# TensorE's expert loop opens with an empty turn, and the last router products stand between its size tests

### What does this kernel compute?

```python
u = rms_norm(x) @ w_in
h = x + concat(short_conv(u), rwkv7(u)) @ w_out
xn = rms_norm(h)
logits = xn @ router_w + router_b              # 32 experts
top_vals, top_idx = top_k(logits, 4)
gates = softmax(top_vals)
for e in range(32):                            # the tokens that chose e
    g = xs[e] @ gu_w[e] + gu_b[e]              # 1024 -> 2048
    glu, lin = min(g[:, 0::2], 7), clip(g[:, 1::2], -7, 7)
    act = glu * sigmoid(1.702 * glu) * (lin + 1)
    y[tokens of e] += gate * (act @ dn_w[e] + dn_b[e])
out = rms_norm(h + y)
```

### What was edited?

TensorE's loop of the first round takes 33 turns. Turn 0 has no expert: its size number is index 0 of `size_i`, which is 0, so none of the four blocks is taken. In it the last logits, ranks and older list products stand ahead of the first size test, the last list product and the warming products between the first and the second test, and the transposes of the first expert's tokens at the end. The tree of tests becomes four tests in a row. Turns 1 to 32 take the experts; a remainder gives the expert's number. The down products stand behind a test of the turn. The later rounds get the tests in a row too. No product is added or left out, and the other engines' code is as before.

```diff
@@ -2674,13 +2674,17 @@
             transposes(TT - 1)
             ranks(TT - 2)
             logit_parts(TT - 1)
-            sum_logits(TT - 1)
-            first_list(TT - 3)
-            first_list(TT - 2)
-            ranks(TT - 1)
-            first_list(TT - 1).then_inc(s_rank, 1)
-            for _ in range(WARM):
-                nc.tensor.matmul(ps[:, 3, :], ident, cst[:, 0:HALF], start=True, stop=True)
+
+            def last_logits():
+                sum_logits(TT - 1)
+                first_list(TT - 3)
+                first_list(TT - 2)
+                ranks(TT - 1)
+
+            def last_list():
+                first_list(TT - 1).then_inc(s_rank, 1)
+                for _ in range(WARM):
+                    nc.tensor.matmul(ps[:, 3, :], ident, cst[:, 0:HALF], start=True, stop=True)
 
             def gate_half(h, m, size):
 
@@ -2779,21 +2783,10 @@
                         last = nc.tensor.transpose(ps[:, 7, k * P:(k + 1) * P], xg2[:, k * P:(k + 1) * P], ident)
                     last.then_inc(s_xt, 1)
 
-            def gate_product(need, n, m):
-                def body(size):
+            def gate_of_size(k, need, n, m):
+                with pe.If(need == k + 1):
                     with pe.Fori(0, 2) as j:
-                        gate_half(2 * n + j, m + 1, size)
-
-                with pe.If(need < 3):
-                    with pe.If(need < 2):
-                        body(SIZES[0])
-                    with pe.Else():
-                        body(SIZES[1])
-                with pe.Else():
-                    with pe.If(need < 4):
-                        body(SIZES[2])
-                    with pe.Else():
-                        body(SIZES[3])
+                        gate_half(2 * n + j, m + 1, SIZES[k])
 
             def down_product(size, n, m, r):
                 o, q = five(n, r), summed(n, r)
@@ -2807,38 +2800,52 @@
                     no_rest()
                 down_third(n, m + 1, q, o)
 
+            def size_at(r, e):
+                return pe.value_load(size_i[0:1, r, bass.ds(e, 1)] if isinstance(r, int) else
+                                     size_i[0:1, bass.ds(r, 1), bass.ds(e, 1)], min_val=0, max_val=len(SIZES))
+
+            def first_round():
+                pe.addr_align(FETCH_BLOCK, offset=1, max_nops=0)
+                with pe.Fori(0, E + 1) as t:
+                    n = (t + E) % (E + 1)
+                    with pe.If(t < 1):
+                        last_logits()
+                    need = size_at(0, t)
+                    gate_of_size(0, need, n, n)
+                    with pe.If(t < 1):
+                        last_list()
+                    for k in range(1, len(SIZES)):
+                        gate_of_size(k, need, n, n)
+                    with pe.If(t > 0):
+                        with pe.If(t < E):
+                            down_product(need, n, n, 0)
+                    with pe.Else():
+                        transpose_tokens(0, 0)
+                        transpose_tokens(0, 1)
+                        pe.wait_ge(s_sz, 2)
+                n = E - 1
+                down_half(n, 0)
+                with pe.If(size_at(0, E) > 1):
+                    down_rest(n)
+                with pe.Else():
+                    no_rest()
+                down_half(n, 1)
+                pe.wait_ge(s_sq2, 2 * TT + 2)
+                nc.tensor.matmul(ps[:, 0, 0:1], stack_all, rows_sq[:, 2:3], start=True, stop=True).then_inc(s_rank, 1)
+
             def expert_pe(r):
-                def size_at(e):
-                    return pe.value_load(size_i[0:1, r, bass.ds(e, 1)] if isinstance(r, int) else
-                                         size_i[0:1, bass.ds(r, 1), bass.ds(e, 1)], min_val=0, max_val=len(SIZES))
-
-                start = tokens_of(r)
-                transpose_tokens(start, 0)
-                transpose_tokens(start, 1)
-                pe.wait_ge(s_sz, 2)
                 if isinstance(r, int):
-                    pe.addr_align(FETCH_BLOCK, offset=1, max_nops=0)
-                with pe.Fori(0, E) as e:
-                    n, m = r * E + e, start + e
-                    size = size_at(e + 1)
-                    gate_product(size, n, m)
-                    if isinstance(r, int):
-                        with pe.If(e < E - 1):
-                            down_product(size, n, m, r)
-                    else:
-                        down_product(size, n, m, r)
-                if isinstance(r, int):
-                    n = E - 1
-                    size = size_at(E)
-                    down_half(n, 0)
-                    with pe.If(size > 1):
-                        down_rest(n)
-                    with pe.Else():
-                        no_rest()
-                    down_half(n, 1)
-                if isinstance(r, int):
-                    pe.wait_ge(s_sq2, 2 * TT + 2)
-                    nc.tensor.matmul(ps[:, 0, 0:1], stack_all, rows_sq[:, 2:3], start=True, stop=True).then_inc(s_rank, 1)
+                    first_round()
+                else:
+                    start = tokens_of(r)
+                    transpose_tokens(start, 0)
+                    transpose_tokens(start, 1)
+                    with pe.Fori(0, E) as e:
+                        n, m = r * E + e, start + e
+                        need = size_at(r, e + 1)
+                        for k in range(len(SIZES)):
+                            gate_of_size(k, need, n, m)
+                        down_product(need, n, m, r)
                 pe.wait_ge(s_xe, 3 * (r + 1) * (E + 1))
 
             rounds(pe, expert_pe)
```

### What does the profiler show before the change?

One profiled execution on the slowest core, in us unless ns is written; L12 is line 12 of the kernel. 1 busy time (PEld: TensorE's weight loads), 2 busy tenths in 40 slices (PEclk: granted clock), 3 DMA queues, 4 the chain that ended last, 5 costly groups with the idle time before them and its releaser, 6 DMA issues.

```text
span 2220.7 us, 50128 instructions
## 1 busy us (share of the span) xinstructions
PE 2155.5 (97%) x19164; PEld 1567.3 (71%) x19165; DVE 1300.2 (59%) x2543; ACT 646.8 (29%) x1161; POOL 352.1 (16%) x356
## 2 busy tenths in 40 slices
PE   8999998899999899999999999999999999999996
PEld 3444445888445777887788877788778877788775
DVE  7776543455655355666656655566655665556664
ACT  3232001444423222222222322222222332223223
POOL 0000001221013111221121211122112211122121
PEclk9999999999998999999999999999999999999998
DMA  3111112333435777988888988799887999789986
GB/s 146 65 48 48 57 57 65 98 106 108 157 115 193 274 282 277 330 306 312 344 281 315 338 330 297 261 328 335 317 318 277 344 341 337 267 297 346 346 314 258
DMA packets 138798, 534.90 MB, mean 241 GB/s; under 512 B 29587, under 2 KB 63527, under 8 KB 89568
## 3 DMA queue, kind: packets, MB, share of 16 engines
q1 hardware_dynamic: 116848, 489.31, 57.0%
q0 software_dynamic: 21904, 44.98, 9.3%
HBM read 484.58 MB, written 40.05 MB: 236 GB/s over the span
## 4 chain that ended last, share of the span: by engine, by line
PE 94%; DVE 2%; issue 2%; DMA 1%; ACT 0%; POOL 0%; SPq 0%; POOLq 0%; DVEq 0%; ACTq 0%
PE ps L2694 42%; PE ps L2737 17%; PE ps L2231 5%; PE ps L2062 5%; PE ps L2513 3%; PE ps L2146 3%; PE ps L2721 2%; PE ps L2330 2%; PE ps L2772 2%; PE ps L2116 1%; PE ps L2504 1%; PE ps L2339 1%; PE ps L2312 1%; DMA arena<-sum_s 1%; PE ps L2344 1%
## 5 line engine op out<-in xcount | busy, mean ns | idle before, releaser
L2694 PE MATMUL ps<-arena 128*128 128x128 f32 (+3 forms) x8192 | 963.8, 280 | 10.4 <-issue 10.4
L2694 PEld LDWEIGHTS ps<-arena 128*128 128x128 f32 x8192 | 957.4, 191 | 22.6 <-issue 22.6
L2737 PE MATMUL ps<-arena 128*64 128x512 f32 x1984 | 393.3, 543 | 2.5
L1916 DVE TENSOR_TENSOR arena<-arena 128x1024 f32<-128x1024 f32 x248 | 294.3, 1218 | 0.0
L2737 PEld LDWEIGHTS ps<-arena 128*64 128x64 f32 x1984 | 140.4, 137 | 206.1 <-issue 187.1
L1192 ACT ACTIVATE arena<-arena 128x160 f32<-128x160 f32 x256 | 86.1, 336 | 644.0 <-DVE arena L1903 644.0
L1903 DVE TENSOR_SCALAR arena<-ps,arena 128x160 f32<-128x160 f32 x256 | 97.7, 382 | 297.6 <-PE ps L2694 296.7
L846 POOL DMA_INDIRECT sum_s<-arena,idx_s x31 | 51.4, 1660 | 892.1 <-ACT arena L1218 892.1
L1201 ACT COPY arena<-arena 128x1024 f32<-128x1024 f32 x186 | 191.4, 1029 | 0.0
L2231 PE MATMUL ps<-arena 128*128 128x512 f32 x280 | 120.6, 592 | 0.8 <-ACT arena L1020 0.8
L1907 DVE SCALAR_TENSOR_TENSOR arena<-arena 128x160 f32<-128x160 f32 x256 | 83.3, 326 | 50.6 <-ACT arena L1192 50.6
(11 more groups left out here) (304 smaller groups left out, 2265.3 us busy)
## 6 DMA issues: line engine op xcount, KB each, us to landing
arena<-gu_w SPq DMA_DIRECT2D x256, 1024.0 KB, 7.3
arena<-dn_w SPq DMA_DIRECT2D x128, 1024.0 KB, 9.8
arena<-dn_b SPq DMA_DIRECT2D x32, 512.0 KB
arena<-w_in_t SPq DMA_DIRECT2D x26, 512.0 KB, 3.2
arena<-arena SPq DMA_DIRECT2D x50, 256.0 KB, 2.7
arena<-w_out SPq DMA_DIRECT2D x2, 2048.0 KB, 12.6
arena<-x SPq DMA_DIRECT2D x8, 512.0 KB, 3.2
xn_s<-arena SPq DMA_DIRECT2D x8, 512.0 KB, 2.7
```

Of the source, the lines that this page charges most:

```text
L1916: nc.vector.tensor_tensor(dst[:, w, :], a[:, w, :], b[:, w, :], op).then_inc(s_ds, 1)
L2694: last = nc.tensor.matmul(ps[:, f % 2, k * C:k * C + size], gslot[f][:, kt, k * P:(k + 1) * P], xT[:, kt, 0:size], start=kt == 0, stop=kt ...
L2737: last = nc.tensor.matmul(ps[rows, bank, 0:width], acts[:, k, :], weights[:, k, :], start=first and k == 0, stop=k == K2 - 1, skip_group_c ...
```

### What were the times without the change?

| What | Value |
| --- | --- |
| measured time, median of 3 | 2222.36 us (2220.97 to 2223.31) |
| time of the profiled execution, and its span | 2222.41 us, 2220.7 us |
| TensorE busy | 2155.5 us, 97% of the span |
| VectorE, ScalarE, GpSimd busy | 59%, 29%, 16% |
| the chain that ended last: TensorE | 94%; gate products (L2694) 42%, quarter products (L2737) 17% |
| last `first_list` products (L2601) | from 710.97 us, TensorE idle for 0.73 us before them, until VectorE (L1744) |
| VectorE writes `size_i` (L1892) | from 714.73 us, 0.39 us |
| largest idle time before gate products (L2694) | 10.4 us, once, put down to "issue" |

### What was predicted before the run?

TensorE was taken to bound the kernel where the change acts. 9.66 - 1 - 1.5 + 2.4 = 9.6 us gained, less about 1 us for a page still missing, gave 8.5 us: 2213.9 us, range 2209 to 2225 us.

### What happened to the run time?

Change in run time: +0.43%.

The changed kernel takes 2232.11 us (median of 6 runs, 2230.57 to 2236.42) and the kernel before 2222.19 us beside it (2220.97 to 2224.59): ratio 1.0043, 95% interval 1.0032 to 1.0053. It is slower by about 10 us, where 8.5 us of gain were forecast.

The account below looks back on a forecast made before the run.

Parts of the forecast that it names:

- The gap before the first expert: Ahead of the first expert product: 9.66 us of "issue", taken as TensorE's first jumps into expert code not there yet.
- The price of a read: Instruction queue reads in the gap before the first expert: about 9.66 / 3 = 3.2 us each, by estimate.
- The sum: Start of the first expert: 9.66 - 1 - 1.5 + 2.4 = 9.6 us gained, less about 1 us: 8.5 us.
- the empty turn hides them: Empty turn before the first expert: jumps into missing code run behind VectorE's last routing steps and the warming products.
- 9.66 - 1 - 1.5 us: Gap before the first expert: 9.66 us, less about 1 us loop control that stays and 1.5 us later lists.
- The delay of the lists: Jump over the first gate block, ahead of the last list product: lists, warming products and transposes some 1.5 us later.
- The clock's 2.4 us: First expert's gate products: 37.39 us against the second's 34.97, the idle time's clock price, 2.4 us counted as gained.
- The risk that was named: All 31 later turns: more tests in series, 0.4 us per turn would lose 12 us, 2226 us; slower chance 0.16.

Follow-up runs that it names:

- second look: Changed kernel with one more test per turn that is never true, which left no branch in the trace; 2231.67 us, ratio 1.0035 to the kernel before.

### Why was the prediction wrong?

The main cause of the measured slowdown is TensorE's control path in the later turns, which the change made longer than the products that cover it, in a kernel that gained only 0.9 us at the start to pay for it. In the changed kernel TensorE sits idle for 5.9 us in 14 of the 31 later turns, 0.27, 0.54 or 0.8 us at a time ahead of gate products of sizes 136, 144 and 160, where the kernel before shows none. With the overlap of products that each of these takes away, the turns cost 6.7 us. With the router products moved out of the loop again, which takes two jumps out of a turn, 0.4 us of the idle time was left; with one jump more per turn it was 9.7 us. No code was read in these turns: the queue with the 16 KB reads of code moved nothing from 740 to 2180 us. Taking the two jumps out did not make the kernel fast again (2232.99 us): there the start up to the second expert was 6.5 us longer than in the kernel before, as the five branches of the empty turn took 22.7 us, and 4.2 us of that profiled execution arose ahead of all this at a lower granted clock. So the empty turn can cost as much at the start as in the turns.

- **The gap before the first expert was read rightly.** The prediction put 9.66 us of idle time down to branches into code that wasn't there. The sequencer's records show two size tests of 6.25 and 6.54 us. With the kernel before changed only so that the first expert's down weights (4 MB) are loaded later, they took 4.07 and 3.40 us, and the idle time fell from 10.4 to 4.9 us. The Trainium skill, "Runtime: NRT & Kernel Launch", section "Instruction fetch mechanics", says that a taken branch to a page outside the window forces a DMA read of that page first; by that rule, the trace agrees: inside each of the seven long branches of the two kernels one 16 KB read starts.
- **The price of a read failed.** The sum took 3.2 us for a read, the gap divided by three reads. But the third read starts at 733.98 us, behind the gap, and there were two long branches, of 6.4 us on average. In these two kernels a branch took 3.0 to 3.6 us before the 4 MB of down weights were being loaded and 5.6 to 6.5 us with them in flight (404 GB/s in the changed kernel from 726 to 731 us).
- **That the empty turn hides them failed.** This is the step that took the forecast gain away: the sum let the branches fit behind the routing steps and the warming products, and kept 9.66 - 1 - 1.5 us of the gap as gain. They do not fit: the changed kernel has three of about 3 us and one of 5.59 us behind the last list product, 14.9 us from 716.5 us on, against warming products that end at 726.51 us. TensorE waited 5.13 us for the transposes. The idle time was moved ahead of the transposes, and the way back through the loop to the first gate products still took 3.8 us from their start. A second look at a program with the same branches in every turn had 19.6 us in place of the 14.9 us, and a start 5.3 us longer.
- **The delay of the lists was too small and in the wrong place.** The sum took 1.5 us for lists, warming products and transposes alike, by the jump ahead of the last list product. That jump took 0.43 us and delayed nothing; TensorE's idle time there stayed 0.73 us. The branch at the loop's entry, which the prediction left out, took 3.62 us and made the last logits and the last list product 2.7 us late, counted from the last tile's transposes. The transposes of the first expert's tokens came 7.4 us late, with the branches of the step above.
- **The clock's 2.4 us hardly came back.** TensorE was idle again, only earlier, and the granted clock was again 0.50 (1.2 GHz) at the first gate products: they took 36.79 us, against 37.39 before, 0.6 us in place of the 2.4 us that the sum gave back.
- **In all, the start** from the last tile's transposes up to the second expert's gate products took 85.54 us in place of 85.67. Without the 0.81 us of idle time of the second expert's turn in it this is a gain of 0.9 us, where 8.5 us were forecast, and in the second look, with 90.83 us, it was a loss.
- **The risk that was named is what happened.** The prediction put the cost of control in the later turns at nothing in its sum and named it as the way to the other side, at 0.4 us per turn, 12 us in 31 turns, with a chance of 0.16 for a slower kernel. It was 6.7 us, 0.2 us per turn on average. The step that failed is that it was taken for the unlikely case because it was hidden before. That it was hidden said nothing of how far: the sequencer's records of the kernel before give 2.16 us of path under 2.73 us of queued products for size 160, and the change adds 1.33 us. It is not the row of tests as such: with that alone in the kernel before the path was 2.64 us, no idle time appeared, and the ratio was 1.0001. It took the row together with the jumps over the empty turn's parts.
- **What is left of the difference is chance.** 2.4 of the 8.2 us between the two profiled executions arose ahead of the last tile's transposes, in a stretch that the change does not touch, with a lower granted clock (0.86 in place of 1.00 from 380 to 400 us). The kernel before with its four tests in a row had 0.74 there and came 4.6 us later. That the clock makes this difference is read from such rows of eight kernels, and was not tried by itself. The 9.9 us between the medians also hold the start, which in the two looks at these branches took 85.54 and 90.83 us; how the six timed runs share these two was not seen.

### What carries over to other kernels?

Ask of every branch that is added to a loop on the busiest engine how long the control path from the last queued product to the next one already is, and how long those products last: the cover is spent silently and then each jump costs its full price, every turn. A piece of code that runs once does not belong in a loop of 33 turns when its skipping costs two jumps in each. And a turn that only walks past code can read that code piece by piece, one after the other (four branches, four reads of 16 KB behind the last list product here), so count its reads against the stretch that is to hide them, at the price that they have while weights are loading.

### What did the runs show of the hardware?

- A jump costs TensorE's sequencer 0.26 to 0.27 us from record to record (200 to 224 ns in the record itself), a test that goes on 0.13 us (68 to 80 ns). The Trainium skill, "Advanced Engine Details and Errata", section "Control Flow Timing", gives about 108 ns for a compare-and-branch; here the measurement decides, and a jump is twice that.
- A branch whose code isn't there took 2.4 to 4.6 us without the down weights in flight and 4.8 to 6.8 us with them (356 and 294 GB/s under the two of the kernel before). Traffic as such is not enough: one of 2.98 us stood beside 246 GB/s of other loads. Inside each a read of 16 KB starts that takes 0.9 to 1.7 us, and the branch ends 1.1 to 1.5 us behind it; the long ones are long because this read starts late, in the kernel before 4.1 us after the branch (726.26 to 730.40 us). The one exception took 2.61 us with the down weights in flight, in the kernel before with its tests in a row: its read had begun 0.45 us ahead of it.
- In the changed kernel the jump over the first gate block took 0.43 us on its first pass, with no read inside it; one of 16 KB had begun at 712.18 us, 3 us ahead of it. In the kernel with the tests in a row and no empty turn, and in the one with the router products ahead of the loop, the same jump took 2.61 and 3.39 us. What decides this was not tried.
- Idle time by turn is in steps of one jump, 0.27 us, to 0.06 us, which made it possible to tell causes of 4 us apart in runs that spread by 6 us.
- The granted clock of the recurrence is different from execution to execution (0.74 to 1.00 from 380 to 400 us over eight kernels), and the later start of the last tile, by up to 5.9 us, goes with it.
